# Moving PSUM copies of two dense parts from ScalarE to VectorE in an eight-core encoder layer

## The edit

In parts 1 and 2 the scaled copy of the `g` half is written by VectorE, from the same bank to the same buffer, just ahead of the taps that it makes anyway; the `a` half stays on ScalarE. In the same parts VectorE makes the copies of the memory queries (8 per part, 128x512) and of the memory attention's outputs (8 per part, 128x512). The order of TensorE is untouched; parts 0 and 3 are as before.

```diff
+COPY_DVE = (1, 2)
...
+    def scaled_by_dve(s, wi, ch):
+        return s in (1, 2) and wi == 1
...
-            elif kind == "q":
+            elif kind == "q" and s not in COPY_DVE:
                 copy(QMT[:, li, 0:512], PS[:, bank("qm", s, li), :], "qm", s, li)
...
-            elif kind == "mo":
+            elif kind == "mo" and s not in COPY_DVE:
...
+                if scaled_by_dve(s, wi, ch):
+                    return
...
                 act.activation(out=cb, in_=PS[:, bank(*job), :], func=AF.Identity, scale=CONVP[:, 2, chunk:chunk + 1],
-                               bias=CONVP[:, 3, chunk:chunk + 1]).then_inc(*mark("cb", *job))
+                               bias=CONVP[:, 3, chunk:chunk + 1]).then_inc(*mark("cba", *job))
...
+            elif kind == "q" and s in COPY_DVE:
+                copy(QMT[:, li, 0:512], PS[:, bank("qm", s, li), :], "qm", s, li)
+            elif kind == "mo" and s in COPY_DVE:
+                half, pos = a[1], order.index(li)
+                if pos and not misc and order[pos - 1] != 4:
+                    dve.wait_ge(*full("w_om", s, order[pos - 1], 1))
+                dst = OTM if misc else OTL[0]
+                copy(dst[:, 4 * half:4 * half + 4, 0:rows], PS[:, bank("mo", s, li, half), :].rearrange("p (b m) -> p b m", b=4)[:, :, 0:rows],
+                     "mo", s, li, half)
...
-                dve.wait_ge(*after("cb", *job))
+                if scaled_by_dve(s, wi, ch):
+                    if ch == 0 and wi == 0:
+                        dve.wait_ge(*full("w_om", s, order[-1], 1))
+                    if ch >= 2:
+                        dve.wait_ge(*after("ag" if wi == 0 else "ht", s, ch - 2))
+                        if wi == 0:
+                            dve.wait_ge(*after("ea", s, ch - 2))
+                    dve.wait_ge(*full(*job))
+                    dve.tensor_scalar(out=cb, in0=PS[:, b, :], scalar1=CONVP[:, 2, chunk:chunk + 1], scalar2=CONVP[:, 3, chunk:chunk + 1],
+                                      op0=ALU.mult, op1=ALU.add).then_inc(*mark("cbd", *job))
+                    dve.wait_ge(*after("cbd", *job))
+                else:
+                    dve.wait_ge(*after("cba", *job))
```

## The program it belongs to

```python
def memory_attention(x, mem_k, mem_v, w_q, w_o):
    q = split_heads(x @ w_q, MEM_HEADS)
    s = jnp.einsum('bhtd,bhmd->bhtm', q, mem_k.astype(q.dtype)).astype(jnp.float32) * (MEM_DH ** -0.5)
    p = jax.nn.softmax(s, axis=-1).astype(x.dtype)
    o = jnp.einsum('bhtm,bhmd->bhtd', p, mem_v.astype(x.dtype))
    return merge_heads(o) @ w_o

def conv_ffn(x, conv_past, w_up, conv_w, conv_b, w_down):
    t = x.shape[1]
    u = x @ w_up
    u_pad = jnp.concatenate([conv_past.astype(u.dtype), u], axis=1)
    c = conv_b
    for j in range(CONV_W):
        c = c + conv_w[j] * u_pad[:, j:j + t]
    a, g = jnp.split(c, 2, axis=-1)
    return (jax.nn.silu(a) * g) @ w_down, u_pad[:, -(CONV_W - 1):]
```

## The kernel as it stood

| what | value |
|---|---|
| median of 3 runs | 2179.16 us (2178.75 to 2214.79) |
| profiled execution, its own time | 2179.49 us |
| span of its slowest core | 2177.9 us (cores: 2162.2 to 2177.9) |
| PE busy | 1782.8 us (82%) |
| ACT (ScalarE) busy | 1438.5 us (66%) |
| DVE (VectorE) busy | 1314.1 us (60%) |
| POOL (GpSimd) busy | 221.9 us (10%) |
| ScalarE scaled copies, L1479 | 176, 135.9 us, 773 ns each |

### Its profile

The page is one execution under the profiler, slowest core; times in us unless marked ns, Lnnn a source line. Parts: engine busy times, 40 slices in busy tenths (PEclk is TensorE's granted clock), DMA queues, the critical chain, the costliest instruction groups (busy, mean ns, idle before and its releaser), DMA issues.

```text
span 2177.9 us, 39097 instructions; the slowest of 8 cores (2162.2 to 2177.9 us)
## 1 busy us (share of the span) xinstructions
PE 1782.8 (82%) x10788; PEld 826.3 (38%) x10788; DVE 1314.1 (60%) x2711; ACT 1438.5 (66%) x2330; POOL 221.9 (10%) x243
## 2 busy tenths in 40 slices
PE   6899688788886787888888878898787878868895
PEld 3454344444433243434333333333333323325442
DVE  2233366656665436686868356675835564666797
ACT  1222243257667686887977878898797888955562
POOL 1000000000000010121210001110000121100231
PEclk9999888789988898999999899999998899999997
DMA  9798664223215254455535203222420222144320
GB/s 170 142 177 199 120 125 89 51 53 68 47 31 137 100 112 115 115 141 143 150 111 170 71 2 119 78 78 68 163 80 1 97 78 78 68 166 163 142 101 40
DMA packets 59677, 226.60 MB, mean 104 GB/s; under 512 B 6912, under 2 KB 24912, under 8 KB 42576
## 3 DMA queue, kind: packets, MB, share of 16 engines
q0 software_dynamic: 20576, 100.00, 23.1%
q1 hardware_dynamic: 34544, 122.01, 15.8%
q10 hardware_dynamic: 4352, 2.10, 0.4%
HBM read 240.57 MB, written 51.25 MB: 134 GB/s over the span
## 4 chain that ended last, share of the span: by engine, by line
PE 42%; DVE 20%; ACT 16%; issue 14%; DMA 5%; DVEq 1%; ACTq 1%; POOL 0%; POOLq 0%; SPq 0%
PE PS L576 8%; PE PS L942 5%; ACT ARENA L1293 4%; PE PS L900 4%; PE PS L1085 3%; PE PS L934 3%; PE PS L904 3%; ACT ARENA L1289 3%; PE PS L587 2%; PE PS L883 2%; PE PS L919 2%; DVE ARENA L1957 2%; DVE ARENA L1952 2%; DVE ARENA L1972 2%; ACT ARENA L1489 1%
## 5 line engine op out<-in xcount | busy, mean ns | idle before, releaser
L1289 ACT ACTIVATE ARENA<-PS 128x1024 f32<-128x1024 f32 (+4 forms) x333 | 299.5, 899 | 146.5 <-PE PS L887 65.2
L942 PE MATMUL PS<-ARENA 128*128 128x512 bf16 (+2 forms) x1376 | 309.0, 374 | 42.2 <-DVE ARENA L1957 27.9
L1387 ACT ACTIVATE ARENA<-PS 128x1024 bf16<-128x1024 f32 (+3 forms) x320 | 287.5, 898 | 71.5 <-PE PS L904 63.9
L1293 ACT ACTIVATE ARENA<-ARENA 128x1024 bf16<-128x1024 f32 (+4 forms) x333 | 310.9, 934 | 1.5
L576 PE MATMUL PS<-ARENA 128*128 128x512 bf16 (+1 forms) x1096 | 275.0, 405 | 8.5 <-DVE ARENA L1668 4.4
L1812 DVE TENSOR_TENSOR ARENA<-ARENA 128x1024 bf16<-128x1024 bf16 (+3 forms) x288 | 175.5, 609 | 138.5 <-ACT ARENA L1293 101.3
L942 PEld LDWEIGHTS PS<-ARENA 128*128 128x128 bf16 x1376 | 130.3, 99 | 199.0 <-issue 67.3
L900 PE MATMUL PS<-ARENA,C 128*128 128x512 bf16 (+3 forms) x640 | 182.1, 368 | 12.9 <-ACT ARENA L1293 12.3
L883 PE MATMUL PS<-ARENA,KT 64*128 64x512 bf16 (+3 forms) x640 | 119.8, 368 | 87.4 <-ACT ARENA L1387 86.9
L2125 POOL TENSOR_TENSOR ARENA<-ARENA 128x512 f32<-128x512 f32 x88 | 138.5, 1574 | 431.6 <-DVE ARENA L1960 431.3
L904 PE MATMUL PS<-ARENA,C 128*128 128x512 bf16 (+3 forms) x608 | 169.9, 363 | 12.8 <-DVE ARENA L1812 12.7
(11 more groups left out here) (220 smaller groups left out, 2399.0 us busy)
## 6 DMA issues: line engine op xcount, KB each, us to landing
ARENA<-w_up SPq DMA_DIRECT2D x22, 1024.0 KB, 4.8
ARENA<-xu POOLq DMA_DIRECT2D x16, 1024.0 KB, 12.2
ARENA<-lnp POOLq DMA_DIRECT2D x24, 512.0 KB, 6.4
ARENA<-w_up POOLq DMA_DIRECT2D x11, 1024.0 KB, 8.7
w_up<-ARENA SPq DMA_DIRECT2D x11, 1024.0 KB, 4.8
ARENA<-xo POOLq DMA_DIRECT2D x16, 512.0 KB, 7.3
y_o<-ARENA POOLq DMA_DIRECT2D x16, 512.0 KB, 3.1
ARENA<-w_dn SPq DMA_DIRECT2D x8, 1024.0 KB, 4.8
```

The costliest lines, as they stand in the source:

```text
L942: ins = pe.matmul(PS[:, b, 0:n], wslot(*wkey)[:, kc, fc * 128:(fc + 1) * 128], XT[:, kc, c0:c0 + n], start=kc == 0, stop=kc == 7)
L1289: act.activation(out=EXPZ_of(z, rows), in_=z, func=AF.Exp, scale=0.125).then_inc(*mark("expz", *key))
L1293: act.activation(out=sp, in_=EXPZ_of(z, rows), func=AF.Ln, bias=1.0, scale=1.0).then_inc(*mark("sp", *key))
L1387: act.activation(out=ATT[it["x"]][:, :, it["q0"]:512], in_=z_of(it), func=AF.Exp, scale=0.125).then_inc(*read_mark("z", *it["job"]))
```

## Measured

About level: a run takes 0.42% less time than it did.

| | before | after |
|---|---|---|
| median of 17 runs | 2181.47 us | 2171.39 us |
| ratio to before, 95% interval | | 0.9958 (0.9950 to 0.9966) |
| profiled execution, slowest core's span | 2177.9 us | 2174.4 us |
| all cores' spans | 2162.2 to 2177.9 | 2151.2 to 2174.4 |

The medians are over all 17 runs, some of which fell in a slower state of one die, and the ratio compares the fast runs alone. The change makes the kernel 9.2 us faster by that ratio (0.0042 x 2181), where 24 us was forecast. The two slowest spans lie closer than the medians: the median core went from 2169.4 to 2159.6 us.

What follows compares the result with a forecast made beforehand. TensorE and ScalarE were taken to bind the feed-forwards together, with only TensorE's idle time recoverable. Gains of 9 and 10 us there plus some 5 us from copies made 24 us, 2179 to 2155 us, range 2137 to 2177.

Steps and rivals of the forecast that it cites:

- Which engines bind: Feed-forwards of parts 1 and 2: TensorE and ScalarE bind together, busy 192.5 and 188.9 of 214 us, 190.0 and 193.2 of 219.
- The step that failed: Parts 1 and 2: VectorE's 52 us of added operations fit its idle time, some 69 and 86 us in the feed-forwards.
- Gate half, part 2: Part 2's feed-forward: ScalarE's load falls 17 us, about half of that on the path, a gain of 10 us.
- Gate half, part 1: Part 1's feed-forward: ScalarE's load falls 17 us, about half of that on the path, a gain of 9 us.
- Query and output copies: Memory queries and outputs, parts 1 and 2: 19 us leave ScalarE, gaining some 5 us, as stages also wait on small steps.
- The way to a loss: Gate halves hold in-order VectorE, delaying running sums and PSUM banks: TensorE waits 0.7 us more in 44 chunks, about 2195 us.
- The sizes of the moved work: Over parts 1 and 2: about 53 us leave ScalarE; VectorE gets 38 operations of about 686 ns per part, 52 us.
- The sum: Whole kernel: feed-forward gains of 9 and 10 us plus some 5 us from copies, 24 us, 2179 to 2155.

## Review

### Why the prediction was wrong in size

The gain was 9.2 us by the timed ratio where 24 us was forecast; the time, 2171.39 us, lies inside the range given, 2137 to 2177 us. That it does is partly luck: one term was too small by 10 us, one had the wrong sign and was off by 19. "Part 1" and "part 2" are the two dense parts that the change touches.

- **Which engines bind.** TensorE and ScalarE were named as the pair that binds the feed-forwards. For ScalarE this was right in the kernel before: in part 2's steady cycle (6.52 us, one chunk with one attention item) it has some 0.35 us idle. TensorE was not at its limit there: it waits 1.1 to 1.5 us of each cycle for a PSUM bank. After the change it is VectorE that has no idle time there.

- **The step that failed: the 52 us of new VectorE work "fits into its idle time".** It was judged by VectorE's total of idle time, 86 us in part 2's feed-forward. The main cause of the missing gain is a collision of two operations that this idle time had kept apart: VectorE's gate multiply of one chunk and GpSimd's product of the two halves of the next. In the kernel before, VectorE waited 1.49 us in each cycle for ScalarE's sigmoid, and the product was over when the multiply began: the multiply took 0.69 us. Relieved of the scaled copy, ScalarE has the sigmoid ready 2.1 us ahead, the multiply begins while the product runs, and takes 1.75 us, in 15 of the 22 chunks. VectorE's cycle is then 7.01 us, 5.95 us of work and 1.06 us of stretching, against 6.52 before, and this feed-forward took 194.9 us instead of 185.6. The bare work would have fitted, 5.95 us against 6.52. With one wait added, so that GpSimd's product starts after the multiply, all work kept, the multiply took 0.68 us, the cycle 5.93, the feed-forward 178.2 us, and the kernel 2154.36 us (ratio 0.9882, 0.9845 to 0.9919) instead of 2171.39. Cutting the product to 8 columns gave 2153.64 us in the changed kernel and nothing in the kernel before (ratio 0.9992, 0.9977 to 1.0007), so it is the meeting of the two that costs and not the product. The Trainium skill, "SBUF — State Buffer", section "Who interferes with whom", states that a VectorE instruction with two SBUF inputs contends with a GpSimd instruction that reads SBUF, and that the port pair they share is an exclusive lock, so that the order of issue decides which of them blocks. The trace agrees to 0.15 us: the stretched multiply ended 0.54 us after GpSimd's product (1717.17 and 1716.63 us), where alone it takes 0.69.

- **Gate half, part 2: forecast a gain of 10 us, measured a loss of 9.3 us.** With the collision removed it was a gain of 7.4 us (185.6 to 178.2), so most of the forecast was there to be had, and the collision turned it into a loss.

- **Gate half, part 1: forecast 9 us, measured 3.9 us.** In the steady stretches ScalarE set the pace before, without idle time, at 6.07 us a chunk; afterwards VectorE does, without idle time, at 6.00. A pair of chunks took 12.2 us at the median before and 12.0 after. Half of TensorE's idle time was more than there was to get. In this part the gate multiply had been stretched before (median 1115 ns of 22 on one core, up to 1801) and was not after (692): it then starts 0.07 us ahead of the product, and the product is the one that takes longer. Whether the end of that stretching gave any of the 3.9 us was not tried.

- **Query and output copies: forecast some 5 us, measured 15.** With these copies alone on VectorE the kernel took 2165.23 us (ratio 0.9931, 0.9907 to 0.9956), and the two memory stages 107.2 and 105.4 us instead of 113.7 and 114.5. They were sized small because these stages wait on chains of small steps; but the copy of the memory outputs was itself a step of such a chain. It stood behind the attention item's activations, and TensorE waited 9.4 us in three waits for it in one memory stage, the longest 3.8 us, against 4.0 us in all for the same copies on VectorE. The rest came mostly through TensorE's clock: after the 3.8 us wait the next eight matmuls ran at a granted clock of 0.50 and took 3.57 us, after the 2.0 us wait at 1.00 and took 1.89. The forecast had no term for this. The query copies brought nothing that the traces show: their cycle is 3.35 us before and after.

- **The way to a loss** (VectorE in program order delays running sums and PSUM banks, some 2195 us) named waits of which one appeared: TensorE's wait for the running sum rose from 5.6 to 28.5 us on one core, while that for PSUM banks fell from 15.5 to 12.0. But it did not outweigh the rest, as the wait for ScalarE's exponentials fell by 15.9 us and the copies gained theirs. Its sum was also off: 44 waits of 0.7 us with nothing given back make 2210 us, and 2195 needs some 15 us given back.

- **The sizes of the moved work.** 53 us were to leave ScalarE and 52 us to reach VectorE; busy time fell by 40.6 us and rose by 58.2. The scaled copy on VectorE took 807 ns, where a plain copy's 686 had been put in. This did not decide the outcome.

- **The sum.** Forecast 5 + 9 + 10 = 24 us. By stages it was 15 + 4 - 9, near 10 us, and by the timed ratio 9.2 us.

### What to carry to other kernels

Idle time of an engine is a place for more work only if what is before and after it may move: write out the engine's sequence for one cycle of the steady state, and see what the work will run beside once its wait is gone. Here a VectorE operation with both inputs in SBUF moved into GpSimd's operation, and one wait on GpSimd, which had time to spare, gave back 17 us. A short copy between two matmuls should be sized by the queue that it stands in, and not by its duration; and where a wait of TensorE is cut short, as here, part of the gain can come from its clock.

### What the runs showed of the hardware that was not expected

- The same gate multiply (128x512, both inputs float32 in SBUF) took 0.68 to 0.69 us alone and 1.75 us beside GpSimd's product; that product took 1.27 us when it ran beside the taps and 1.75 us when it began 0.07 us after the bf16 running sum, whose 0.69 us were untouched. In part 1 after the change the multiply starts 0.07 us ahead of the product, and there the multiply keeps its 0.69 us and the product takes 1.76. So in these traces the one that comes second pays, on either engine, and a chain of three can pay twice.
- The taps, which read PSUM and SBUF, took 0.74 us with and without GpSimd's product beside them.
- The scaled copy on VectorE took 807 ns against 775 on ScalarE for the same 128x512 from PSUM; the plain copy 689 ns against 601. The move made each operation longer and still shortened the kernel where its place in the queue counted.
- After 3.82 us without a matmul TensorE ran eight matmuls of 128x512 at a granted clock of 0.50, in 3.57 us; after 2.04 us without one it ran the same eight at 1.00, in 1.89 us.
